# The last lot of an expert layer: gate and up expert by expert, down by column halves

## The chip, the cores and the metric

One core of a Trainium2 chip runs the whole program. The metric is the device time in microseconds (us) of that core. The times below are of separate executions; the profile is of one more.

## The reference

A decoder trunk of two layers for 256 positions of width 1024, all in fp32. Each layer has a mixer (attention of two kinds side by side) and then a mixture of experts, both with a norm ahead and a residual add behind; a last norm follows. Only the experts matter here (routing shortened):

```
# 32 experts in 4 groups; each token takes 2 experts of one group, with weights `combine`
h = silu(einsum('nd,edf->nef', x, w_gate)) * einsum('nd,edf->nef', x, w_up)   # d 1024, f 256
h = h * combine[..., None]
y = einsum('nef,efd->nd', h, w_down)
```

An expert's gate, up and down matrices are 1 MB each, so the weights of a layer's experts are 96 MB, and each is read once.

## The kernel before

**Lots.** The experts of a layer are done in 8 lots of 4 (LOTS, LOT). Each expert has 32 slots for tokens (SLOTS), so a lot fills 128 partitions. For each lot TensorE gathers the tokens (`pe_tokens`, with the one-hot matrix `sel`), turns them (`pe_turn_tokens`, into `xg`, k-major), and multiplies gate and up of four experts into bank 0, 32 rows each, as four column groups of the array: for each of 8 slices k of the depth, four matmuls, one per expert, so the first of them waits until all four experts have landed. ScalarE does Silu, VectorE multiplies (`hs`), TensorE turns `hs` (bank 1), VectorE copies it to `hT`, and TensorE multiplies with the down weights into banks 4 and 5 (one for each half of the 1024 columns). ScalarE copies bank 4 to `ys[:, 0]`, VectorE bank 5 to `ys[:, 1]`; TensorE combines each half with `wT` into banks 6 and 7 (two tiles of 128 tokens), and VectorE adds these to `h` (L696). While a lot is in work the tokens of the next are gathered and turned; the last lot has no next.

**Lot 0** is done otherwise (`pe_split_experts`, L731): an expert at a time, with eight matmuls that fall into four column groups by k % 4, into a bank of its own (4 + e); ScalarE copies each bank to SBUF (`part`, L519), and four matmuls with the constant `stack` sum the four groups of each and place them in bank 0.

**Weights.** SP's queue issues all loads in order. The ring has 10 slots of 2 MB. A lot takes six: four with gate and up of one expert (two transfers of 1 MB, L817, one contiguous piece of 8 KB per partition), two with the down weights of a pair of experts (two transfers of 1 MB each, L823, pieces of 4 KB). A slot is loaded again when the matmuls that read it are done (`A.room`). Behind the last lot of layer 0 stand the weight columns of layer 1's mixer (L858), behind that of layer 1 the final gain (L885), on the same queue.

**Branches.** Every engine reads the number of rounds ahead of the last lot (more than one if an expert got over 32 tokens; with these inputs it is one). The last lot is written into both arms of the branch.

**Code.** All matmuls of the experts are issued from one helper, so they are L705 in the profile; the other mixer matmuls are L1349. A matmul of fp32 appears as two instructions.

Of the kernel before, what the change touches and what calls it, by code (L numbers as in the profile page):

```python
# [27 lines left out]
P = 128  # L28
T = 256
TT = T // P  # L30
# [186 lines left out]
def trunk(nc, x, stream, kvb, router_w, params, table, consts, onehot, masks, w_gate, w_up, w_down, out, at):  # L217
    ctx = ExitStack()
    with ctx:
# [289 lines left out]
        def act_lots(act, q, it0, some):  # L509
            for g in some:  # L510
                if g == 0:
                    act_tokens(act, q, it0)
                act_lot(act, q, g, it0 + g)

        def act_lot(act, q, g, it):
            if q in main and g == 0:
                for e in range(LOT):
                    A.spent(act, q.key(0, e))
                    nc.scalar.activation(part[e], bank[4 + e][:, :], ACT.Copy).then_inc(sem("part_ready"), 1)  # L519
                act.wait_ge(sem("summed"), q.l + 1)  # L520
            else:
                q.up_done(act, g, it)
# [148 lines left out]
        def dve_lots(dve, V, q, it0, some):  # L671

            for g in some:
# [14 lines left out]
                if g + 2 < LOTS:  # L688
                    pick(dve, V, q, it + 2)
                q.down_done(dve, g, it)  # L690
                V.tensor_copy(ys[:, 1, :], bank[5][:, :]).then_inc(q.y1_ready, 1)
                for hf in range(2):
                    for tt in range(TT):
                        dve.wait_ge(q.combined, it * 4 + (2 * hf + tt + 1))
                        dst = h[:, tt, hf * HALF:(hf + 1) * HALF]
                        V.tensor_tensor(dst, dst, bank[6 + tt][:, :], ALU.add).then_inc(q.added, 1)  # L696
# [33 lines left out]

        def pe_split_experts(pe, q, it):  # L731

            for hf in range(2):
                pe.wait_ge(q.x_ready, it * 2 + hf + 1)
            for e in range(LOT):
                q.landed(pe, 0, e, it)
                w = q.weights(0, e).rearrange("p (w k f) -> p k w f", w=2, k=KD)
                for k in range(KD):
                    cg = SLOTS * (k % 4)
                    ins = mm_(bank[4 + e][cg:cg + SLOTS, :].rearrange("p (w f) -> p w f", w=2),  # L740
                              xg[:, k, e * SLOTS:(e + 1) * SLOTS], w[:, k], k < 4, k >= 4)
                q.used(ins, 0, e)
            for e in range(LOT):
                pe.wait_ge(sem("part_ready"), q.l * LOT + e + 1)
                ins = mm_(bank[0][e * SLOTS:(e + 1) * SLOTS, :], c("stack"), part[e], True, True)
            ins.then_inc(sem("summed"), 1)

        def pe_lots(pe, q, it0, some):

            for g in some:  # L750
                it = it0 + g
                if g == 0:
                    pe_tokens(pe, q, it0)
                    pe_turn_tokens(pe, q, it0)
                if q in main and g == 0:
                    pe_split_experts(pe, q, it)
                else:
# [21 lines left out]

                pe.wait_ge(q.h_ready, it + 1)  # L780
                downs = []
                for pair in range(LOT // 2):
# [15 lines left out]
                for hf in range(2):  # L798
                    pe.wait_ge((q.y0_ready, q.y1_ready)[hf], it + 1)
                    for tt in range(TT):  # L800
                        if hf:
                            pe.wait_ge(q.added, it * 4 + (tt + 1))
                        mm_(bank[6 + tt][:, :], wT[:, g % 2, tt * P:(tt + 1) * P], ys[:, hf, :], True, True)\
                            .then_inc(q.combined, 1)

# [4 lines left out]
        def _(sp):  # L810
            def expert(l, slot, g, j, landed):

                if j < LOT:
                    half = slot.rearrange("p (w n) -> p w n", w=2)
                    for w, src in enumerate((w_gate, w_up)):
                        one = src[l, g * LOT + j:g * LOT + j + 1].rearrange("e (p k) f -> p (e k f)", k=KD)
                        sp.dma_start(half[:, w, :], one).then_inc(landed, 16)  # L817
                else:
                    half = slot.rearrange("p (e j n) -> p e j n", e=2, j=2)
# [5 lines left out]
            def expert_loads(l):  # L825

                for i in range(ITEMS):
# [3 lines left out]
                    if i < ARENA and (s in (5, 6, 7, 8) or l == 0 and s == 9):  # L831
                        B.read(sp, ("o", l, HEADS - 1))
                    expert(l, A.slot(key), i // FIRST, i % FIRST, A.landed[s])

# [892 lines left out]
```

## Time and profile before

| | us |
|---|---|
| three runs | 729.5, 733.37, 733.96 (median 733.37) |
| the profiled execution, whole | 733.42 |
| its span, first to last instruction | 731.3 |
| TensorE busy (matmul) | 617.6 (84% of the span) |
| VectorE / ScalarE busy | 264.1 / 127.2 |
| DMA, SP's queue: share of 16 engines over the span | 78.3% |
| mean granted TensorE clock | 0.926 of full |

The span is what the profile's rows are counted in; the profiled execution took 2.1 us more than its span. Shares of busy time are means over stages with different limits: the mixers are work of TensorE, the expert stages move 96 MB each.

### The profile page before, as it was taken

The page shows a single profiled execution, that of the slowest core. Times are in us where ns is not written, and L with a number is a line of the kernel's source. Part 1 is how long each engine was busy: PE and PEld are TensorE (multiplying, and loading weights), DVE is VectorE, ACT ScalarE, POOL GpSimd, SP SyncE. Part 2 cuts the span into 40 slices and gives each one's busy share as a digit, 9 for nine tenths or more (in the row PEclk, how much of TensorE's full clock was granted, in tenths as well). Part 3 has the DMA queues.
Part 4 walks back from the last instruction along what each step waited for, and adds up shares of the span by engine and source line. Part 5 has one row for each costly group of instructions (what it writes and reads, how often), then busy time and mean ns, then how long its engine had stood idle before and what let it go on. Part 6 is the DMA issues. An engine that isn't in the chain of part 4 may idle for free.

```text
span 731.3 us, 8286 instructions
## 1 busy us (share of the span) xinstructions
PE 617.6 (84%) x3302; PEld 318.4 (44%) x3302; DVE 264.1 (36%) x743; ACT 127.2 (17%) x294; POOL 13.7 (2%) x16
## 2 busy tenths in 40 slices
PE   5979899799989659696999999997999895785964
PEld 3858645443333223131684875445433341331321
DVE  2244732643445043130310524526344540513204
ACT  2032632221001001010301422313301010100102
POOL 1140000000000000000000000000000000000000
PEclk9989999899999888797999999998999998977978
DMA  9991509879999999999993332379599999999991
GB/s 340 426 362 20 230 29 415 360 300 418 416 414 421 415 418 418 414 421 414 421 371 116 116 115 116 117 281 407 229 423 414 416 419 414 421 414 417 418 400 71
DMA packets 41519, 240.74 MB, mean 329 GB/s; under 512 B 3872, under 2 KB 4368, under 8 KB 23296
## 3 DMA queue, kind: packets, MB, share of 16 engines
q1 hardware_dynamic: 39296, 233.11, 78.3%
q0 software_dynamic: 1792, 6.62, 2.6%
q8 instruction: 31, 0.51, 0.3%
q10 hardware_dynamic: 384, 0.37, 0.2%
q14 instruction: 16, 0.13, 0.1%
HBM read 239.01 MB, written 4.51 MB: 333 GB/s over the span
## 4 chain that ended last, share of the span: by engine, by line
PE 56%; DMA 22%; SPq 14%; DVE 5%; issue 2%; ACT 1%; DVEq 0%; ACTq 0%
PE bank L1349 31%; DMA ring<-in_up 21%; PE bank L705 21%; SPq L817 10%; SPq L823 4%; PE bank L1360 1%; DMA con<-in_consts 1%; PE bank L727 1%; PE bank L1536 1%; ACT scratch L506 0%; PE bank L1538 0%; PE bank L1537 0%; DVE uT L668 0%; DVE u L1113 0%; DVE scratch L554 0%
## 5 line engine op out<-in xcount | busy, mean ns | idle before, releaser
L705 PE MATMUL bank<-ring,uT 128*32 128x512 f32 x1024 | 136.7, 693 | 68.3 <-DMA ring<-in_up 66.3
L705 PEld LDWEIGHTS bank<-ring,uT 128*32 128x32 f32 x1024 | 40.5, 125 | 161.9 <-issue 159.4
L1349 PE MATMUL bank<-uT,ring 128*128 128x256 f32 x400 | 92.5, 390 | 1.5 <-DVE ring L1104 1.2
L1349 PEld LDWEIGHTS bank<-uT,ring 128*128 128x128 f32 x400 | 76.9, 195 | 14.7 <-DVE ring L1104 2.5
L680 DVE TENSOR_TENSOR silhs<-silhs,bank 128x256 f32<-128x256 f32 x16 | 6.7, 421 | 200.8 <-ACT silhs L523 200.8
L705 PE MATMUL bank<-u,sel 128*128 128x512 f32 x128 | 62.3, 631 | 5.2 <-DVE sel L643 5.2
L705 PE MATMUL bank<-uT,wT 128*128 128x512 f32 x128 | 63.0, 615 | 0.2
L705 PE MATMUL bank<-ring,hT 128*32 128x512 f32 x512 | 58.2, 595 | 1.0 <-DVE hT L684 1.0
L1349 PE MATMUL bank<-ring,u 128*128 128x512 f32 x128 | 57.8, 599 | 0.0
L523 ACT ACTIVATE silhs<-bank 128x256 f32<-128x256 f32 x16 | 6.1, 383 | 259.6 <-PE bank L705 259.6
L696 DVE TENSOR_TENSOR h<-h,bank 128x512 f32<-128x512 f32 x64 | 44.0, 688 | 16.3 <-PE bank L705 16.3
L705 PEld LDWEIGHTS bank<-u,sel 128*128 128x128 f32 x128 | 24.3, 200 | 41.9 <-issue 41.9
L705 PEld LDWEIGHTS bank<-uT,wT 128*128 128x128 f32 x128 | 21.4, 188 | 42.1 <-issue 34.1
L1349 PEld LDWEIGHTS bank<-ring,u 128*128 128x128 f32 x128 | 23.3, 190 | 26.3 <-issue 26.2
L1349 PE MATMUL bank<-ring 128*64 128x256 f32 (+5 forms) x256 | 30.8, 341 | 3.1 <-DVE ring L1180 1.1
L1349 PE MATMUL bank<-ring,uT 128*128 128x512 f32 (+1 forms) x96 | 32.1, 489 | 0.0
L705 PEld LDWEIGHTS bank<-ring,hT 128*32 128x32 f32 x512 | 15.0, 109 | 32.6 <-issue 31.1
L1349 PEld LDWEIGHTS bank<-ring 128*64 128x64 f32 (+2 forms) x256 | 21.6, 161 | 16.0 <-issue 11.3
L506 ACT ACTIVATE scratch<-bank 128x512 f32<-128x512 f32 x16 | 16.9, 1058 | 62.6 <-PE bank L705 62.6
L1260 DVE TENSOR_TENSOR h<-h,bank 128x512 f32<-128x512 f32 x16 | 11.0, 688 | 44.7 <-PE bank L1349 44.6
L1225 DVE CUSTOM_DVE_ANT_0 ring<-bank,ring 128x256 f32<-128x256 f32 (+1 forms) x48 | 15.2, 354 | 30.8 <-PE bank L1349 30.8
L658 DVE COPY scratch<-bank 128x512 f32<-128x512 f32 x16 | 16.6, 1037 | 17.0 <-PE bank L705 17.0
(158 smaller groups left out, 537.5 us busy)
## 6 DMA issues: line engine op xcount, KB each, us to landing
ring<-in_gate SPq DMA_DIRECT2D x64, 1024.0 KB, 19.4
ring<-in_up SPq DMA_DIRECT2D x64, 1024.0 KB, 20.0
ring<-in_down SPq DMA_DIRECT2D x64, 1024.0 KB, 22.8
ring<-in_stream SPq DMA_DIRECT2D x12, 2048.0 KB, 26.8
bias_rows<-short_rows POOLq DMA_DIRECT2D x2, 1536.0 KB, 26.5
ring<-in_stream SPq DMA_DIRECT2D x2, 1024.0 KB, 8.9
ring<-bias_rows POOLq DMA_DIRECT2D x2, 1024.0 KB, 15.1
h<-in_x SPq DMA_DIRECT2D x2, 512.0 KB, 4.7
```

Of the source, the lines that this page charges most:

```text
L506: nc.scalar.activation(by_depth(1), bank[3][:, :].rearrange("s (d k) -> s d k", k=KD), ACT.Copy).then_inc(q.xt1_ready, 1)
L658: V.tensor_copy(by_depth(0), bank[2][:, :].rearrange("s (d k) -> s d k", k=KD)).then_inc(q.xt0_ready, 1)
L696: V.tensor_tensor(dst, dst, bank[6 + tt][:, :], ALU.add).then_inc(q.added, 1)
L705: return nc.tensor.matmul(o, lhsT, rhs, start=start, stop=stop, **kw)
L727: ins = nc.tensor.transpose(bank[2 + hf][:, k * P:(k + 1) * P], xt[:, (4 * hf + k) * P:(4 * hf + k + 1) * P], ident)
L817: sp.dma_start(half[:, w, :], one).then_inc(landed, 16)
L823: sp.dma_start(half[:, e], one).then_inc(landed, 16)
L1225: ins = V.tensor_tensor_reduce(wts[:, j, c0:c1], src[:, c0:c1], add[:, c0:c1], scale, -3e38, ALU.add, ALU.max, nm[:, j, 8 + seg:9 + seg])
L1260: ins = V.tensor_tensor(dst, dst, src[:, :], ALU.add)
L1349: return carry(nc.tensor.matmul(o, lhsT, rhs, start=start, stop=stop, **kw))
L1360: ins = carry(nc.tensor.transpose(o[:, j * P:(j + 1) * P], src, ident))
L1536: nc.tensor.transpose(o[:, 0:P], w[:, T:BLK], ident)
```

## The change

Three things change, all in the last lot of a layer's main round. `pe_split_experts`, with its copies by ScalarE and its stacking sum, now serves the last lot as well as lot 0; experts 2 and 3 first wait until the lot before has added its second half, since they use banks 6 and 7. The down weights are loaded by column halves of all four experts in place of all columns of pairs of experts. They are multiplied and combined one half after the other: TensorE multiplies half 0, waits for its copy, combines it, and then does half 1; VectorE adds half 0 before it copies half 1.

```diff
+        def by_expert(q, g):
+            return q in main and g in (0, LOTS - 1)
+        def by_column(q, g):
+            return q in main and g == LOTS - 1
+        def split_lots(q, g):
+            return 2 * q.l + (g > 0)
         def act_lot(act, q, g, it):
-            if q in main and g == 0:
+            if by_expert(q, g):
                 for e in range(LOT):
-                    A.spent(act, q.key(0, e))
+                    A.spent(act, q.key(g, e))
                     nc.scalar.activation(part[e], bank[4 + e][:, :], ACT.Copy).then_inc(sem("part_ready"), 1)
-                act.wait_ge(sem("summed"), q.l + 1)
+                act.wait_ge(sem("summed"), split_lots(q, g) + 1)
...
-                q.down_done(dve, g, it)
-                V.tensor_copy(ys[:, 1, :], bank[5][:, :]).then_inc(q.y1_ready, 1)
                 for hf in range(2):
+                    if hf == by_column(q, g):
+                        q.down_done(dve, g, it)
+                        V.tensor_copy(ys[:, 1, :], bank[5][:, :]).then_inc(q.y1_ready, 1)
                     for tt in range(TT):
                         dve.wait_ge(q.combined, it * 4 + (2 * hf + tt + 1))
...
-        def pe_split_experts(pe, q, it):
+        def pe_split_experts(pe, q, g, it):
...
             for e in range(LOT):
-                q.landed(pe, 0, e, it)
+                if g and e >= 2:
+                    pe.wait_ge(q.added, (it - 1) * 4 + (e + 1))
+                q.landed(pe, g, e, it)
...
+        def pe_combine(pe, q, g, it, hf):
+            pe.wait_ge((q.y0_ready, q.y1_ready)[hf], it + 1)
+            for tt in range(TT):
+                if hf:
+                    pe.wait_ge(q.added, it * 4 + (tt + 1))
+                mm_(bank[6 + tt][:, :], wT[:, g % 2, tt * P:(tt + 1) * P], ys[:, hf, :], True, True)\
+                    .then_inc(q.combined, 1)
...
                 pe.wait_ge(q.h_ready, it + 1)
+                if by_column(q, g):
+                    for hf in range(2):
+                        q.landed(pe, g, LOT + hf, it)
+                        down = q.weights(g, LOT + hf).rearrange("p (e j n) -> p e j n", e=LOT, j=2)
+                        for j in range(2):
+                            for e in range(LOT):
+                                ce = e * SLOTS
+                                ins = mm_(bank[4 + hf][ce:ce + SLOTS, :], hT[:, j, ce:ce + SLOTS], down[:, e, j, :],
+                                          j == 0, j == 1)
+                                if hf == 1 and j == 0 and e == 0:
+                                    q.used(ins, g, LOT)
+                        if hf == 0:
+                            ins.then_inc(q.y_done, 1)
+                            pe.wait_ge(q.w_ready, it + 1)
+                        else:
+                            q.used(ins, g, LOT + 1)
+                        pe_combine(pe, q, g, it, hf)
+                    continue
...
+                elif one_half:
+                    quarter = slot.rearrange("p (w e n) -> p w e n", w=2, n=HALF)
+                    for w in range(2):
+                        i, n = g * LOT + 2 * w, (j - LOT) * HALF
+                        two = w_down[l, i:i + 2, :, n:n + HALF].rearrange("e (j p) d -> p (e j) d", p=P)
+                        sp.dma_start(quarter[:, w], two).then_inc(landed, 16)
                 else:
                     half = slot.rearrange("p (e j n) -> p e j n", e=2, j=2)
```

The other lots keep the old order; their combining moves into `pe_combine` unchanged.

## Rows read from the trace of the kernel before

**Rows 1.** The page's slices: GB/s moved in each fortieth of the span.

```profile
GB/s 340 426 362 20 230 29 415 360 300 418 416 414 421 415 418 418 414 421 414 421 371 116 116 115 116 117 281 407 229 423 414 416 419 414 421 414 417 418 400 71
```

**Rows 2.** The chain of waits, layer 0's end, then layer 1's: start, us, what.

```profile
308.61 25.86 DMA ring<-in_up
...
334.70 10.04 PE bank L705 x64
...
352.18 1.97 PE bank L705 x4
...
354.17 0.70 DVE h L696
...
722.99 0.70 DVE h L696
```

**Rows 3.** The timeline, 314 to 351: start, us, engine, line, operation, out<-in.

```profile
314.08 12.05 SPq L823 DMA_DIRECT2D ring<-in_down  x4
...
323.51 3.95 PE L705 MATMUL bank<-uT,wT 128*128 128x512 f32 x8
...
327.47 17.96 SPq L858 DMA_DIRECT2D ring<-in_stream  x6
...
344.76 0.38 ACT L523 ACTIVATE silhs<-bank 128x256 f32<-128x256 f32 x1 [22.24 <-PE bank L705]
...
346.61 3.64 PE L705 MATMUL bank<-ring,hT 128*32 128x512 f32 x32 [0.52 <-DVE hT L684]
...
348.60 0.60 ACT L527 ACTIVATE uT<-bank 128x512 f32<-128x512 f32 x1 [3.45 <-PE bank L705]
...
350.34 0.69 DVE L691 COPY uT<-bank 128x512 f32<-128x512 f32 x1 [3.79 <-PE bank L705]
```

**Rows 4.** Line L823 by short windows: down transfers of the last lots, issue and landing.

```profile
L823 SPq DMA_DIRECT2D ring<-in_down x2: 379/1648/2917, 314.1 to 314.5; - x2
...
DMA to landing us min/median/max: 23.0/24.6/26.2
...
L823 SPq DMA_DIRECT2D ring<-in_down x1: 4314/4314/4314, 321.8 to 321.8; - x1
...
DMA to landing us min/median/max: 24.0/24.0/24.0
...
L823 SPq DMA_DIRECT2D ring<-in_down x1: 3997/3997/3997, 690.8 to 690.8; - x1
...
DMA to landing us min/median/max: 23.7/23.7/23.7
```

**Rows 5.** The timeline of lot 0 of layer 0, where experts are split already.

```profile
147.80 7.07 PE L705 MATMUL bank<-ring,uT 128*32 128x512 f32 x64 [0.99 <-DVE uT L668]
...
149.78 0.60 ACT L519 ACTIVATE uT<-bank 128x512 f32<-128x512 f32 x1 [4.18 <-PE bank L705]
...
155.13 1.49 PE L705 MATMUL bank<-scratch,con 128*32 128x512 f32 x3
...
155.54 1.28 ACT L523 ACT_TABLE_LOAD   x1
```

**Rows 6.** DMA queues (packets, MB, share) in 316:333, 304.5:313.5 and 2:14.

```profile
q1 hardware_dynamic: 983, 7.03, 100.0%
...
q1 hardware_dynamic: 919, 3.72, 103.3%
...
q10 hardware_dynamic: 384, 0.37, 12.4%
```

**Rows 7.** Line L858, its first transfer, issued at 327.5: time to landing.

```profile
DMA to landing us min/median/max: 23.2/23.2/23.2
```

**Rows 8.** Short windows: busy time of each engine, granted clock (PEclk), DMA share, GB/s.

```profile
330.00:330.50 0.50, 0.00 (x0) 0.00 (x0) 0.00 (x0) 0.00 (x0) 0.00 (x0) 0.75 0.91 377
135.00:136.00 1.00, 0.82 (x7) 0.85 (x7) 0.90 (x11) 0.20 (x1) 0.00 (x0) 0.84 1.02 426
```

**Rows 9.** The timeline of TensorE ahead of layer 0's experts.

```profile
135.18 1.43 PE L1349 MATMUL bank<-mem,con 128*128 128x64 f32 x8 [2.45 <-DVE mem L572]
```

More of the change, by code:

```diff
@@ L735, in pe_split_experts @@
             for e in range(LOT):
-                q.landed(pe, 0, e, it)
-                w = q.weights(0, e).rearrange("p (w k f) -> p k w f", w=2, k=KD)
+                if g and e >= 2:
+                    pe.wait_ge(q.added, (it - 1) * 4 + (e + 1))
+                q.landed(pe, g, e, it)
+                w = q.weights(g, e).rearrange("p (w k f) -> p k w f", w=2, k=KD)
                 for k in range(KD):
@@ L741, in pe_split_experts @@
                               xg[:, k, e * SLOTS:(e + 1) * SLOTS], w[:, k], k < 4, k >= 4)
-                q.used(ins, 0, e)
+                q.used(ins, g, e)
             for e in range(LOT):
-                pe.wait_ge(sem("part_ready"), q.l * LOT + e + 1)
+                pe.wait_ge(sem("part_ready"), split_lots(q, g) * LOT + e + 1)
                 ins = mm_(bank[0][e * SLOTS:(e + 1) * SLOTS, :], c("stack"), part[e], True, True)
             ins.then_inc(sem("summed"), 1)
+        def pe_combine(pe, q, g, it, hf):
[5 more added lines that the diff above has]
+                    .then_inc(q.combined, 1)
         def pe_lots(pe, q, it0, some):
@@ L754, in pe_lots @@
                     pe_turn_tokens(pe, q, it0)
-                if q in main and g == 0:
-                    pe_split_experts(pe, q, it)
+                if by_expert(q, g):
+                    pe_split_experts(pe, q, g, it)
                 else:
@@ L798, in pe_lots @@
                 for hf in range(2):
[L799 to L804, printed above, removed]
+                    pe_combine(pe, q, g, it, hf)
         block = ctx.enter_context(nc.Block())
@@ L810, in _, with expert @@
         def _(sp):
-            def expert(l, slot, g, j, landed):
+            def expert(l, slot, g, j, landed, one_half=False):
                 if j < LOT:
@@ L832, in expert_loads @@
                         B.read(sp, ("o", l, HEADS - 1))
-                    expert(l, A.slot(key), i // FIRST, i % FIRST, A.landed[s])
+                    g = i // FIRST
+                    expert(l, A.slot(key), g, i % FIRST, A.landed[s], by_column(main[l], g))
             def more_rounds(l):
```

## Prediction

> **What bounds the kernel now.** I read three views in this order. The page's slices first: through the two expert stages the core moves about 415 GB/s, slice after slice, and nothing in between comes near it [rows 1]. Then the chain of waits: in every lot from the third on it runs through the landing of the last gate/up tile. For the last lot of layer 0 the up tile of its fourth expert is issued at 308.61, lands 25.86 later (334.47), and TensorE, which had been idle, starts at 334.70, 0.23 behind the landing [rows 2]. So ahead of that landing nothing that an engine does faster can help; the layer's end is what follows it. Last the timeline of that tail [rows 3]: 10.04 us of gate/up matmuls [rows 2], Silu at 344.76, down matmuls from 346.61, the copies of ys, the combining matmuls, the copy of y1 at 350.34; by the chain the last add starts at 354.17 and takes 0.70, so the layer ends at 354.87, 20.4 us behind the landing. In layer 1 the last add ends at 722.99 + 0.70 = 723.69 [rows 2].
>
> The decisive thing lies beside this chain: when do the down weights land? They are issued behind gate and up. In layer 0 the first of the four 1 MB transfers lands at 314.1 + 23.0 = 337.1, the second at 314.5 + 26.2 = 340.7, the fourth at 321.8 + 24.0 = 345.8 [rows 4]; in layer 1 the fourth lands at 690.8 + 23.7 = 714.5 [rows 4]. The down matmuls now start at 346.61 for want of hT, only 0.8 us behind their weights. So the tail is compute on top of a second landing 0.8 us below it. Whatever shortens the compute by more than that meets the landing.
>
> **Part 1, gate and up by expert.** Removed: 32 matmuls that begin when all four experts are there. Added: eight matmuls per expert as each lands, four copies by ScalarE, four stacking matmuls, and waits on added, part_ready and summed. The kernel does exactly this in lot 0, so the prices are rows: the first copy starts 1.98 behind the start of the matmuls and takes 0.60; the table load right behind the fourth copy starts at 155.54, so that one started at 154.94, 5.16 after the first: 1.72 per expert, and 0.26 from an expert's end to its copy. The stacking ends at 155.13 + 1.49 = 156.62 [rows 5]. From the start of the fourth expert (147.80 + 3 x 1.72 = 152.96) to there is 3.66; Silu can start 0.02 later, call it 3.7. The table load of lot 0 (1.28) follows from the Exp of the router; the last lot stands behind another Silu with only Copy between, and I cost it at nothing; if it came, it would mostly lie in the slack computed below.
>
> TensorE is done with the lot before at 323.51 + 3.95 = 327.46 [rows 3]. An expert's gate and up are 2.1 MB, 5.1 us at 413 GB/s [rows 6]; counted back from 334.5, expert 2 lands at 329.4, 1 and 0 at 324.3 and 319.2. The queue runs 0 and 1 to 330.9, expert 2 to 332.6, then waits 2.1 for expert 3 at 334.7. The wait on added (banks 6 and 7) asks for adds of the lot before, which follow its last matmuls at once, while experts 0 and 1 run: free. Silu: 334.70 + 3.7 = 338.4 instead of 344.76, 6.3 earlier. From Silu to the first down matmul is 346.61 - 344.76 = 1.85 [rows 3], so hT is there at 340.3.
>
> **Part 2, down by column halves.** With pairs of experts as now, part 1 would be worth little: the downs would start at 345.8 + 0.24 = 346.0 instead of 346.6. The new layout lets the first half start when two transfers have landed: 340.7 + 0.24 = 340.9. Half 0 then: y0 copy 348.60 - 346.61 = 1.99 behind the start, 0.60 long [rows 3]; it is combined behind that copy, no longer beside half 1. The start of combining stands 0.07 behind a copy, as the downs behind that of hT; from there to the end of the second add I take 2.69 (354.17 + 0.70 - 352.18), of which TensorE works 1.97 [rows 2]. Half 0 is thus added by 340.9 + 1.99 + 0.60 + 0.07 + 2.69 = 346.2, and TensorE is free at 345.5. The new wait for y0_ready ahead of half 1's matmuls idles TensorE by about 0.9; what is queued behind it is half 1, whose weights are not there yet. VectorE's new order (half 0's adds ahead of the copy of y1) costs nothing for the same reason: y1 is wanted at about 348.4.
>
> Half 1 starts at L + 0.24, L being the landing of the fourth transfer. Then 1.99 to the y1 copy, 0.69 for it [rows 3], 0.07, 2.69: the last add ends at L + 5.68.
>
> **How L moves.** The down transfers keep their bytes, but their contiguous pieces in memory shrink from 4 KB to 2 KB, 512 packets per MB for 256. No row has 2 KB packets. Nearest: 7.03 MB of gate/up in 983 packets over 17 us at 100.0% of 16 engines is 277 ns for 7.15 KB; 3.72 MB of mostly down in 919 packets over 9 us at 103.3% is 162 ns for 4.05 KB [rows 6]. A line through both gives 11.8 ns a packet plus 37.1 ns per KB, so 2.05 KB costs 88 ns for the 164 of twice the size: over the 64 extra packets of each engine +0.8 us on the whole 4.19 MB. But their throughput is the same, 413 GB/s in both: +0. The far row is the first us of the kernel, 384 packets of 0.96 KB on average at 62 ns (12.4% of 12 us x 16) [rows 6]: a line from it to the 4 KB row gives 97 ns, +2.0 us. I take +0.4, between the two readings of the nearest rows, and keep 0 and 2.0. The Trainium skill ("DMA: Bandwidth & Descriptors", Why small descriptors are slow) has about 3 extra cycles per packet beside one per 32 bytes, which by an estimate from that page is 67 for 64 against 131 for 128, 2.3% or 0.24 us here; the rows neither show nor exclude it.
>
> SP is held longer at the downs (it waits for room in the rings, 12.05 for four already [rows 3]); behind it stand only the next layer's columns. The first of them lands at 327.5 + 23.2 = 350.7 now [rows 7], L + 4.9; with L later by 0.4 that is 351.1, and the first projection matmul wants it at 351.9 + 2.7. From there on layer 1's mixer is bound by TensorE and its expert loads wait for slots that TensorE frees, so layer 0's gain travels on whole.
>
> **The sum.** Layer 0: L = 346.2, end 351.9 for 354.87: -3.0. Layer 1: L = 714.9, end 720.6 for 723.69: -3.1. The profiled execution took 733.42 in all (span 731.3 plus 2.1 around it), which is the median of the three runs (733.37) to 0.01%. 733.4 - 6.1 = **727.3**.
>
> **Slack of the compute path.** Half 1 starts at 346.4; TensorE could start it at 340.3 + 1.99 + 0.60 + 0.07 + 1.97 = 344.9 if nothing but hT held it, and at 345.5 behind half 0's landing. So 0.9 to 1.5 us of lateness upstream are free. Two things may use it. One: TensorE must branch at the lot's start (the last lot stands in both arms of the branch on the rounds); now 7 us of waiting hide this. SP's branch stands between the end of its downs (314.08 + 12.05 = 326.13) and 327.47, 1.34 [rows 3]; as much on TensorE leaves the wait for expert 3 at 0.8, no cost. Two: the clock.
>
> **Rivals.**
> (a) The clock falls in the new 2.1 us gap. Now it falls to its lower level (1.2 of 2.4 GHz) at about 330.2, with the engine idle since 327.46 [rows 8]; but a shorter wait, 2.45, ending at 135.18 [rows 9], was also followed by a fall, with small matmuls running again [rows 8]. At the lower level expert 3 and the stacking take twice their time, 1.7 + 0.9 more, so that hT comes at about 343, half 0 is combined by 347.5, and half 1 starts 1.1 late: 727.3 + 2.2 = 729.5. Against: three experts run back to back right ahead of the gap. The Trainium skill ("TensorE: Matmul & The Clock Gate", HAM oscillation) tells of a kernel that waits for DMA ahead of each tile and meets every tile cold; by that rule (a) would be the time. Today's wait of 7.2 us agrees with it, the new one is much shorter. I give (a) 0.15.
> (b) Slower than before: the 2 KB packets. It decides when the fourth transfer lands 3.0 + 0.4 = 3.4 us later than now, i.e. when the four take 14.7 instead of 11.3 us. If bytes moved at the far row's pace (62 ns for 0.96 KB, so 132 ns for 2 KB) the four would take 128 x 132 = 16.9 us for the 10.5 of 4 KB packets: L + 6.4, +3.0 per layer, 739.4. For: it is a measured pace of small packets. Against: those write to main memory and run beside other queues. 0.06. A milder form, +2.0, gives 727.3 + 3.2 = 730.5; 0.12.
> (c) The landing is earlier than I think. In the tail the four downs take 11.3 us where 4.19 MB at 413 GB/s take 10.15; if what holds them back is gone, and 2 KB costs nothing, L is 344.6, 1.6 earlier, and as much in layer 1: 724.1. 0.14.
> (d) The edit doesn't do what it says: half 0's transfers don't land ahead of half 1's. They are issued in order on the queue whose order the landings above keep; 0.03, and then 732.
>
> **How the numbers follow.** Forecast 0.50; its own range 726 to 729. The range must leave out (b) at its worst and (d), and holds (c) and the sum of +2.0 and a part of (a): 724.0 to 731.5. One per cent (7.3 us) is about what a measurement can tell here; the three runs differ by 0.6%. Faster by over 1% means below 726.1: (c), and the low edge of the forecast, 0.27. Slower by over 1%: the hard form of (b), 0.06. Within: 0.67.
>
> **What would show it.** Silu of the last lot at about 338.4; four ScalarE copies there, the last at 336.7; down matmuls in two bursts, from 340.9 and from 346.4, with TensorE idle between; half 0's adds before the copy of y1; the fourth down landing 11.7 behind the last up; the last add 5.7 behind that landing; the same in layer 1. I am wrong if the chain of waits still goes through the last up tile and TensorE to the end, if the granted clock in 334 to 338 is 0.5, or if the downs' packets take over 100 ns.

## The result, and the profile after

| us | before | after |
|---|---|---|
| runs made together, 20 each: median (lowest to highest) | 731.31 (728.84 to 734.19) | 733.84 (732.45 to 737.89) |
| ratio after/before, 95% interval | | 1.0047 (1.0028 to 1.0066) |
| the profiled execution: whole, span | 733.42, 731.3 | 733.67, 731.6 |
| mean granted TensorE clock | 0.926 | 0.944 |

The change costs 0.47%, 3.4 us (2.0 to 4.8). The forecast was 727.3, which is 0.8% below the profiled execution of the old kernel, with a range of 724.0 to 731.5; the measured median lies above the range. The line numbers moved: the matmuls L705 are L718, the Silu L523 is L535, the down loads of the last lot L823 are L860, the last adds L696 are L709.

The two profiled executions differ by only 0.25 us, and that misleads. The executions of both kernels fall into two groups some 4 us apart (before: 728.8 to 730.2 and 732.4 to 734.2; after: 732.5 to 733.9 and 735.3 to 737.9), and the profiled one is of the upper group before and of the lower group after. A measure that does not depend on this is the time from the first gathering matmul of a layer's experts to the last add of the layer, called the stage below. For both layers together it is 431.2 us in the profile before and 435.6 after. Two more traces of the old kernel give 432.2 and 431.9, three more of the new one 435.9, 435.5 and 435.8 (e8, e13 to e16 below). So the whole loss lies in the expert stages: +3.9 us on the means. In the first pair of traces a quicker mixer hid it: the first gathering matmul starts at 139.19 before and at 135.56 after.

The chain of waits of the new kernel at the end of layer 0 (start, us, what):

```profile
322.01 1.96 PE bank L718 x4
323.97 6.02 issue
329.99 5.34 PE bank L718 x21
335.32 0.42 issue
335.75 5.45 PE bank L718 x46
...
341.22 0.61 ACT scratch L531
...
342.95 0.39 ACT silhs L535
...
344.80 1.97 PE bank L718 x16
...
346.79 0.61 ACT uT L539
...
347.54 3.85 PE bank L718 x20
...
351.41 0.70 DVE uT L705
...
352.16 2.00 PE bank L718 x4
...
354.18 0.70 DVE h L709
```

No DMA stands in this stretch, where [rows 2] had the up tile: no landing decides the end here. "issue" is time in which the engine waits for nothing that the profile shows. Between the last matmul of lot 6 (323.97) and the first of lot 7 (329.99) lie 6.02 us of it, though experts 0 and 1 have landed by 323.97. In the old kernel the same matmuls followed 7.2 us of waiting for the up tile. Layer 1, from its chain:

```profile
694.07 1.96 PE bank L718 x4
696.02 5.71 issue
701.73 10.26 PE bank L718 x72
...
713.86 1.97 PE bank L718 x16
...
723.23 0.70 DVE h L709
```

Layer 1 has the stop of 5.71, and none behind its first 21 matmuls.

What the idle time did to the clock in layer 0, in short windows (busy of PE, PEld, DVE, ACT, POOL; PEclk; DMA share; GB/s):

```profile
328.00:330.00 2.00, 0.01 (x3) 0.04 (x4) 0.00 (x0) 0.00 (x0) 0.00 (x0) 0.79 1.00 402
330.00:332.00 2.00, 2.00 (x12) 0.64 (x16) 0.00 (x0) 0.00 (x0) 0.00 (x0) 0.50 1.00 387
334.00:335.00 1.00, 1.00 (x5) 0.00 (x0) 0.00 (x0) 0.28 (x1) 0.00 (x0) 0.50 1.04 367
336.00:337.00 1.00, 1.00 (x12) 0.28 (x8) 0.00 (x0) 0.00 (x0) 0.00 (x0) 1.00 1.05 383
```

The lot starts at the lower level, 1.2 GHz, and the first 21 matmuls take 5.34 us (0.25 each), the next 46 take 5.45 (0.12 each). The four experts, 6.9 us at 1.72 each, take 11.2 with the second stop of 0.42. They end at 341.2 instead of the forecast 336.4; Silu is at 342.95, not 338.4. In layer 1 the clock is back sooner:

```profile
703.00:704.00 1.00, 1.00 (x8) 0.22 (x4) 0.00 (x0) 0.00 (x0) 0.00 (x0) 0.50 1.04 389
705.00:706.00 1.00, 1.00 (x16) 0.28 (x11) 0.00 (x0) 0.60 (x1) 0.00 (x0) 1.00 1.08 385
```

So the layers differ. From the last up tile's landing (331.98 and 704.11) to the end of the last add it is 22.9 us in layer 0 and 19.8 in layer 1, against 20.4 and 20.6 before.

The last transfer of down weights of each layer (line L860; first the issue, then the time to landing), for [rows 4]:

```profile
L860 SPq DMA_DIRECT2D ring<-in_down x2: 3188/6064/8939, 319.3 to 328.3; - x2
...
DMA to landing us min/median/max: 15.7/18.6/21.5
```

```profile
L860 SPq DMA_DIRECT2D ring<-in_down x1: 2983/2983/2983, 700.6 to 700.6; - x1
...
DMA to landing us min/median/max: 15.3/15.3/15.3
```

It lands at 328.3 + 15.7 = 344.0 and at 700.6 + 15.3 = 715.9. The last up tile is there at 332.0 and 704.1: 12.0 and 11.8 for the four, where the old kernel has 11.3 and 11.4. While only down weights move, SP's queue shows (packets, MB, share of 16 engines; 336 to 340 after, then 338.5 to 342.5 before):

```profile
q1 hardware_dynamic: 769, 1.53, 104.0%
```

```profile
q1 hardware_dynamic: 419, 1.67, 104.0%
```

That is 4 x 16 x 1.04 / 769 = 87 ns a packet of 2 KB (forecast 88), and 382 GB/s, where pieces of 4 KB move 417. The page's slices, each 18 us long, are too coarse to show it.

### The profile page after: what moved, and what is told of

Its sections match the earlier page's. It is cut to its first block, busy times and chain, and to the rows that moved or that the text cites. A ratio compares the mean times of both kernels' runs of the same rounds, so it can differ in the third digit from the quotient of the medians.

```text
span 731.6 us, 8328 instructions
## 1 busy us (share of the span) xinstructions
PE 612.9 (84%) x3318; PEld 314.4 (43%) x3318; DVE 264.0 (36%) x743; ACT 132.0 (18%) x302; POOL 13.7 (2%) x16
## 4 chain that ended last, share of the span: by engine, by line
PE 63%; DMA 15%; SPq 13%; DVE 5%; issue 4%; ACT 1%; DVEq 0%; ACTq 0%
PE bank L1393 31%; PE bank L718 28%; DMA ring<-in_up 14%; SPq L854 7%; SPq L866 5%; PE bank L740 1%; PE bank L1404 1%; DMA con<-in_consts 1%; PE bank L1580 1%; PE bank L1582 0%; PE bank L1581 0%; DVE uT L680 0%; DVE u L1157 0%; DVE scratch L566 0%; PE bank L799 0%
## 5 line engine op out<-in xcount | busy, mean ns | idle before, releaser
L718 PE MATMUL bank<-ring,uT 128*32 128x512 f32 x1024 | 130.0, 660 | 69.8 <-DMA ring<-in_up 55.6
L718 PEld LDWEIGHTS bank<-ring,uT 128*32 128x32 f32 x1024 | 37.5, 120 | 159.3 <-issue 156.9
L1393 PE MATMUL bank<-uT,ring 128*128 128x256 f32 x400 | 89.7, 381 | 1.5 <-DVE ring L1148 1.2
L1393 PEld LDWEIGHTS bank<-uT,ring 128*128 128x128 f32 x400 | 75.0, 190 | 13.2 <-DVE ring L1148 1.9
L718 PE MATMUL bank<-u,sel 128*128 128x512 f32 x128 | 65.0, 654 | 5.2 <-DVE sel L655 5.2
L718 PE MATMUL bank<-uT,wT 128*128 128x512 f32 x128 | 63.0, 615 | 3.4 <-DVE uT L705 1.6
L718 PE MATMUL bank<-ring,hT 128*32 128x512 f32 x512 | 58.7, 596 | 1.0 <-DVE hT L696 1.0
L709 DVE TENSOR_TENSOR h<-h,bank 128x512 f32<-128x512 f32 x64 | 44.0, 687 | 25.2 <-PE bank L718 25.2
L535 ACT ACTIVATE silhs<-bank 128x256 f32<-128x256 f32 x16 | 6.1, 384 | 215.1 <-PE bank L718 215.1
L718 PEld LDWEIGHTS bank<-u,sel 128*128 128x128 f32 x128 | 25.2, 207 | 43.4 <-issue 43.4
L718 PEld LDWEIGHTS bank<-uT,wT 128*128 128x128 f32 x128 | 21.4, 188 | 45.5 <-issue 35.1
L1393 PEld LDWEIGHTS bank<-ring,u 128*128 128x128 f32 x128 | 23.3, 190 | 26.3 <-issue 26.2
L718 PEld LDWEIGHTS bank<-ring,hT 128*32 128x32 f32 x512 | 14.8, 109 | 32.9 <-issue 31.4
L1393 PEld LDWEIGHTS bank<-ring 128*64 128x64 f32 (+2 forms) x256 | 21.6, 161 | 16.0 <-issue 11.2
## 6 DMA issues: line engine op xcount, KB each, us to landing
ring<-in_gate SPq DMA_DIRECT2D x64, 1024.0 KB, 19.4
ring<-in_stream SPq DMA_DIRECT2D x12, 2048.0 KB, 22.9
```

The lines of the kernel that those rows point to most:

```text
L718: return nc.tensor.matmul(o, lhsT, rhs, start=start, stop=stop, **kw)
L1393: return carry(nc.tensor.matmul(o, lhsT, rhs, start=start, stop=stop, **kw))
```

## Experiments

U is the landing of the last up tile, L that of the fourth down transfer, hT the start of the first down matmul, E the end of the last add, all of a layer's last lot, in us. A pair is layer 0 / layer 1, a range is over both layers and all traces. "Stage" is the time from the first gathering matmul to E, both layers added. "Ratio" is the time over that of the kernel before, run on the same chip. The runs e1 to e3 and e5 to e12 are edits of the changed kernel; e4 is one of the old kernel.

| | stage | L-U | hT-U | E-L | E-U | ratio (95%) |
|---|---|---|---|---|---|---|
| before, three traces | 431.2, 432.2, 431.9 | 11.3-11.4 | 11.4-12.4 | 8.4-9.2 | 19.7-20.6 | |
| changed, four traces | 435.6, 435.9, 435.5, 435.8 | 11.5-12.2 | 9.2-13.6 | 7.5-11.9 | 19.2-23.7 | 1.0047 (1.0028-1.0066) |
| e1 | 426.7 | 10.8/10.5 | 5.7/5.7 | 5.5/5.5 | 16.2/16.0 | 0.9963 (0.9944-0.9982) |
| e2 | 432.3 | 11.3/11.3 | 12.7/11.4 | 9.7/8.4 | 21.0/19.7 | 1.0054 (1.0032-1.0076) |
| e3 | 434.2 | 11.9/11.8 | 12.0/10.8 | 10.2/9.1 | 22.1/20.9 | 1.0043 (1.0028-1.0059) |
| e4 | 434.1 | 10.2/10.1 | 11.6/12.2 | 9.7/10.3 | 19.9/20.4 | 1.0042 (1.0021-1.0062) |
| e5 | 427.7 | 11.7/11.6 | 7.3/6.4 | 5.7/6.4 | 17.4/18.0 | 0.9933 (0.9906-0.9960) |
| e6 | 427.9 | 11.7/11.7 | 7.4/6.5 | 5.8/6.4 | 17.4/18.1 | one time, 727.09 |
| e7 | 436.5 | 10.2/10.2 | 10.3/10.3 | 11.3/9.7 | 21.5/19.9 | 1.0045 (1.0024-1.0065) |
| e8 (the change again) | 435.9 | 12.2/11.5 | 13.2/9.2 | 11.0/7.7 | 23.2/19.2 | 1.0046 (1.0024-1.0068) |
| e9 | 426.7 | 11.8/11.7 | 6.5/6.5 | 6.4/6.5 | 18.1/18.2 | 1.0008 (0.9987-1.0030) |
| e10 | 426.2 | 11.8/11.7 | 6.5/6.5 | 5.5/6.5 | 17.2/18.1 | 1.0089 (1.0057-1.0122) |
| e11 (e1 again) | 426.4 | 10.7/10.6 | 5.7/5.7 | 5.5/5.5 | 16.2/16.1 | 0.9970 (0.9947-0.9993) |
| e12 | 427.0 | 10.7/11.7 | 7.0/7.1 | 6.3/5.5 | 17.0/17.2 | 0.9931 (0.9904-0.9958) |

**e1: TensorE branches a lot earlier.** Lots 6 and 7 both stand in the arms; the jump falls where TensorE waits for lot 6's weights anyway.

```diff
-                pe_lots(pe, main[l], LOTS * l, range(LOTS - 1))
+                pe_lots(pe, main[l], LOTS * l, range(LOTS - 2))
                 pe.wait_ge(sem("rounds_known"), l + 1)
...
-                    pe_lots(pe, main[l], LOTS * l, range(LOTS - 1, LOTS))
+                    pe_lots(pe, main[l], LOTS * l, range(LOTS - 2, LOTS))
```

> The changed kernel, with TensorE's branch on the number of rounds moved one lot forward: lots 6 and 7 now both stand in the arms. Theory A (after its branch TensorE has no instructions for about 6 us, 6.02 and 5.71 in the trace, which the wait for weights hid in lot 6's place and in the old last lot): the idle time moves ahead of lot 6, where TensorE waits 7 to 8 us for weights anyway. The last lot then starts right behind lot 6, Silu comes 3.7 to 4.0 us behind the last up tile instead of 10.7 and 7.7, and the last add about 5.7 us behind the landing of the last down transfer (17.5 behind the last up tile, against 22.9 and 19.8 in the changed kernel and 20.4 and 20.6 in the one before). Ratio to the kernel before 0.990 to 0.993. Theory B (the loss is the serial order of the two column halves, 1.8 us per layer in the trace, or the 2 KB packets): the branch moves nothing at the end, ratio stays at 1.003 to 1.006.

Its timeline, the tail of layer 0 (start, us, engine, line, operation, idle before and what ended it):

```profile
325.04 5.36 PE L718 MATMUL bank<-ring,uT 128*32 128x512 f32 x48
...
332.86 1.92 PE L718 MATMUL bank<-ring,uT 128*32 128x512 f32 x16 [2.46 <-DMA ring<-in_up]
...
336.57 0.38 ACT L535 ACTIVATE silhs<-bank 128x256 f32<-128x256 f32 x1 [1.14 <-PE bank L718]
...
338.42 1.92 PE L718 MATMUL bank<-ring,hT 128*32 128x512 f32 x16 [0.52 <-DVE hT L696]
...
343.51 1.92 PE L718 MATMUL bank<-ring,hT 128*32 128x512 f32 x16 [0.41 <-DMA ring<-in_down]
```

This is the tail that the prediction drew. Three experts run back to back behind lot 6, and the fourth waits 2.46 (forecast 2.1). Silu comes 3.9 behind the up tile (forecast 3.7, plus 0.2). The down matmuls come in two bursts, the second released by its landing, and E is 5.5 behind L (forecast 5.7). The clock is 1.00 in 331 to 332, inside the wait. What was a stop before lot 7 lies now under the wait for lot 6's weights:

```profile
301.57 4.30 PE L718 MATMUL bank<-ring,uT 128*32 128x512 f32 x21 [6.72 <-DMA ring<-in_up]
306.38 5.34 PE L718 MATMUL bank<-ring,uT 128*32 128x512 f32 x43 [0.50 <-issue]
```

Only the second, small stop behind the first 21 matmuls stays, now in lot 6. Moving one branch turned a loss into a gain, though a smaller one than expected: 0.9963 for 0.990 to 0.993. **e11** is the same kernel on another chip, beside e9 and e10:

> The first run's kernel again beside the two others: ratio 0.994 to 0.998, the last add 5.7 us behind the landing of the last down transfer in both layers.

Gap, tail and sign came out again, and the ratio is in its range.

**e2: gate and up by expert alone**, the downs by pairs as before (`by_column` returns False).

> The changed kernel with the down weights loaded, multiplied and combined as before; gate and up of the last lot stay split by expert. From hT to the last add this takes 8.26 us (both layers before) for 10.07 (both layers after). Theory A (branch): hT still comes 12.8 us behind the last up tile in layer 0, and 9.8 in layer 1, where the downs then wait for their weights at 11.6; ends at 21.1 and 19.9 behind the last up tile for 20.4 and 20.6 before: ratio 0.999 to 1.001. Theory B (the serial order is the whole loss): taking it away leaves the gain of part 1, at most 0.6 us per layer: ratio 0.998. Both have the idle 6 us of TensorE ahead of the last lot in the trace; if it is not there, theory A falls.

**e3: the downs by columns alone** (`by_expert` is g == 0 only, `split_lots` is the layer).

> The changed kernel with gate and up of the last lot as before (all four experts together); the down weights stay in column halves. TensorE's idle time behind the branch is hidden by the wait for the last up tile, as before. hT comes 12.1 us behind the last up tile as before, behind all down weights, so the halves' order is pure cost: 10.07 us for 8.26 from hT to the last add. Theory A and B both: +1.8 us per layer, ratio 1.004 to 1.006. If it is 1.000, the 1.8 us are not what the order costs; if it is over 1.008, the 2 KB packets cost more than the 0.4 to 0.7 us that the landings show.

In e2 6.15 and 5.54 us of "issue" stand ahead of lot 7, as in the full change: they come with part 1. Its ratio, 1.0054, is above what either theory gave (0.999 to 1.001, or 0.998). E3 has the old wait for the up tile, so it shows what part 2 costs where hT, not the landing, is last. Its chain:

```profile
342.45 1.97 PE bank L718 x16
...
345.19 3.85 PE bank L718 x20
...
351.83 0.70 DVE h L709
```

From hT's first matmul to the last add 352.53 - 342.45 = 10.1 us, and the same in the full change (354.88 - 344.80), where the old order, with the two halves side by side, took 354.87 - 346.61 = 8.3 [rows 2, 3]. Stacking one half behind the other costs 1.8 us per layer if both are late. The ratio of e3 agrees with its stage (+2.4 us to the mean of before, 3.1 by the ratio); e2's does not (+0.5 against 3.9, at least 2.3), though its profiled execution (731.12) is itself 3.4 us below its median.

**e4: the kernel before with e1's earlier branch.**

> The kernel before, with TensorE's branch one lot earlier and nothing else. Theory A: the fetch of instructions is hidden behind the wait for weights in either place; ratio 0.999 to 1.001, and the waits of TensorE for the last up tile stay 7 to 8 us in lots 6 and 7. If it is faster or slower by more, moving the branch does something of its own that has to be taken off the first run.

I expected nothing, as the old kernel hides the jump in its 7.2 us. It lost 3.1 us. Its tails behind U are those of before; the stage is 2.3 longer, since U itself comes later against the start of the stage, while L-U shrinks to 10.2. The same short L-U is in e7, and nearly in e1. So an earlier branch costs something upstream. A likely reason is that TensorE stops while it holds ring slots that SP wants; no run shows through which slot.

**e5: no branch on TensorE at all**, and no read of the rounds; this leaves out further rounds, which these inputs don't need. **e6: the read stays, the branch goes** (the edit shown).

```diff
                 pe_lots(pe, main[l], LOTS * l, range(LOTS - 1))
                 pe.wait_ge(sem("rounds_known"), l + 1)
                 r_end = pe.value_load(nrounds[0:1, 0:1], min_val=1, max_val=ROUNDS)
-                with pe.If(r_end > 1):
...
-                with pe.Else():
-                    pe_lots(pe, main[l], LOTS * l, range(LOTS - 1, LOTS))
+                pe_lots(pe, main[l], LOTS * l, range(LOTS - 1, LOTS))
```

> The changed kernel with TensorE's program for the experts written straight on: lots 0 to 7, then the next layer, no read of the number of rounds and no branch. It leaves out TensorE's part of further rounds, which these inputs don't need. Theory A (behind a taken branch TensorE waits about 6 us for its instructions, which come by DMA through engines that are busy with weights): no idle time marked issue between lots 6 and 7, last add about 5.7 us behind the landing of the last down transfer in both layers, as in the first run; and since no instructions are fetched anew ahead of the last up tile, it is 1 us per layer quicker than the first run or equal to it: ratio to the kernel before 0.986 to 0.993. Theory B (the idle 6 us is something else, e.g. a wait on a semaphore that the trace can't name): it is still there.

> As the fifth run (no branch on TensorE, further rounds left out), but TensorE still waits for and reads the number of rounds from SBUF ahead of lot 7. Theory A (the jump costs the time): idle time between lots 6 and 7 under 2 us. Rival (the read of a register from SBUF holds the sequencer): 5 us or more, as in the changed kernel. Time 720 to 728.

E6's timeline of TensorE:

```profile
321.14 3.95 PE L718 MATMUL bank<-uT,wT 128*128 128x512 f32 x8
325.03 5.36 PE L718 MATMUL bank<-ring,uT 128*32 128x512 f32 x48
333.57 3.60 PE L718 MATMUL bank<-ring,uT 128*32 128x512 f32 x16 [3.19 <-DMA ring<-in_up]
```

Lot 7 follows lot 6 without a gap. The wait and the register read cost nothing; the 6 us come with the branch. Two things are worth reading further. First, the fourth expert takes 3.60 for 1.92: here, behind a wait of 3.19, the clock did fall, as rival (a) had it; in e5 too (2.99, then 3.54; clock 0.50 in 333 to 335). That fall cost little: hT comes 7.3 and 7.4 behind U for e1's 5.7, and E-L is 5.7 and 5.8 for 5.5, so 0.2 to 0.3 us at the end where (a) had 1.1 a layer. The longer E-U (17.4 for 16.2) is mainly L, which lands 11.7 behind U and not 10.8. Second, in layer 1 the clock fell at another place, in a wait of 1.3 us for half 0's weights. In e5:

```profile
704.09 3.44 PE L718 MATMUL bank<-ring,hT 128*32 128x512 f32 x16 [1.26 <-DMA ring<-in_down]
```

These 16 matmuls take 1.92 in e1. Half 1 then starts behind its landing, and E-L is 6.4. The same shows in layer 1 of e6 and e10 and in both layers of e9. The prediction had no such fall.

**e7: e1 with the downs by pairs**: part 2's worth where the jump is covered.

> The first run (TensorE's branch one lot earlier, gate and up by expert) with the down weights loaded, multiplied and combined as before, by pairs of experts. What column halves are worth when hT is early: all downs start 0.24 us behind the fourth landing, and 8.26 us later the layer ends: 8.5 behind that landing for 5.7 in the first run, less 0.5 for its 4 KB packets (fourth down landing 10.2 behind the last up tile for 10.7). So 2.3 us per layer slower than the first run, ratio to the kernel before about 1.003 where the first run has 0.996. If both are equal, the halves bring nothing even with their cover; if the fourth landing comes no earlier, the 0.5 us is not the packets' size.

```profile
320.43 22.62 DMA ring<-in_down
343.05 0.14 issue
343.18 8.46 PE bank L718 x36
```

TensorE, done with gate and up, waits for the pairs, the clock falls (0.50 in 343 to 345), and 36 matmuls take 8.46 where e2's took 5.55. So part 2 is worth E-U 21.5 and 19.9 less 16.2 and 16.0, 4.6 us a layer, or by the ratios 1.0045 against 0.9963, 6 us in all. That is more than the 2.3 per layer expected. The slower matmuls of the trace account for part of it: with half 0 in work, e1 kept its clock there.

**e8: the changed kernel again, on e5's and e7's chip.**

> The changed kernel itself once more, on the chip of these runs, as the pair of the others and for a second trace of it. Both theories: ratio 1.003 to 1.006; TensorE idle by 5.5 to 6.1 us ahead of lot 7 in both layers, granted clock at its lower level when it starts; the last add 20 to 23 us behind the last up tile, depending on when in the fetch the clock comes back.

**e9: the arms swapped.** The common arm comes first in the code and is reached without a jump; the jump over the other arm comes behind the lot.

```diff
-                with pe.If(r_end > 1):
+                with pe.If(r_end < 2):
+                    pe_lots(pe, main[l], LOTS * l, range(LOTS - 1, LOTS))
+                with pe.Else():
                     pe_lots(pe, main[l], LOTS * l, range(LOTS - 1, LOTS))
```

> The changed kernel with the arms of TensorE's branch exchanged: the one that runs comes first and is fallen into, and the jump over the other arm stands behind the last lot's last matmul. Theory A (the jump costs 5.5 to 6 us of waiting for instructions, wherever it is taken): no idle time of that kind ahead of lot 7; in layer 0 it appears behind the last combining matmul, so the next layer's first turn of h starts 5 to 6 us behind that matmul in place of about 3; in layer 1 TensorE has no work behind the lot and it costs nothing. Sum: about -3 in layer 1, -3 plus 3 in layer 0; ratio to the kernel before 0.994 to 0.998. Theory B (the conditional branch costs it even when it is not taken): idle 6 us stay ahead of lot 7, ratio 1.003 to 1.006.

```profile
349.65 1.98 PE L718 MATMUL bank<-uT,wT 128*128 128x512 f32 x4 [0.81 <-DVE uT L705]
356.24 3.65 PE L1404 MATMUL bank<-con,h 128*128 128x128 f32 x16 [4.60 <-issue]
```

Nothing stands ahead of lot 7 any more (it starts at 327.44, when lot 6 ends) and the stage is 5 us shorter than before. The stop is now ahead of the next mixer, 4.60 us: from E to the next layer's first gathering matmul it is 158.3 us, where every kernel without a jump in that stretch has 152.7 to 153.6. Some 5 us gained, some 5 given back: 1.0008, where 0.994 to 0.998 was expected.

**e10: the branch ahead of lot 0.** The rounds are counted ahead of the choice of tokens; the arms hold all eight lots.

> The changed kernel with TensorE's branch ahead of lot 0 of each layer, and VectorE counting the rounds ahead of its first pick (about 0.8 us later for the pick). The jump is taken where few weights are under way. Theory A in its full form (the fetch waits behind weights in the DMA engines): the wait of TensorE is well under 6 us, 2 to 4; it stands on the path, though, so each layer starts that much later, and gains 1 us at its end because nothing is fetched anew ahead of the last up tile: ratio 0.994 to 1.000. If the wait is 6 us here too, the load of the engines is not what makes it long. From the start of the first gate/up matmul on, the layer should be as short as in the run without any branch.

```profile
141.74 5.43 PE L718 MATMUL bank<-u,sel 128*128 128x512 f32 x8 [9.06 <-issue]
```

The chain has "135.65 6.09 issue" ahead of this row: the selection is ready at 135.6 and TensorE starts 6.09 later, in the worst place there is. The number of rounds, which the branch waits for, is written by 134.6, so the stop may be up to 7.1 us long. It is at least as long as behind lot 6, though SP's queue fills only 63% of the DMA engines' time in 134 to 143, for 102% in 318 to 341 of the changed kernel; that a full queue lengthens it is not shown. The stage is as short as in e9, but each layer starts 6 us later, and the ratio is 1.0089, where 0.994 to 1.000 was expected.

**e12: what the runs point to**: layer 0 as e1, layer 1 as e9, where the jump of the swapped arms falls behind the last lot of all and only the final norm follows.

> The changed kernel with TensorE's branch one lot earlier in layer 0 (as in the first run) and with exchanged arms ahead of lot 7 in layer 1 (as in the ninth), where TensorE has no work behind the jump. Theory A: the first run's gain, plus the 1 us or less that the fetch ahead of the last up tile cost layer 1. Ratio to the kernel before 0.993 to 0.997, layer 1's last add 16.5 to 17.5 us behind its last up tile. If the clock falls between the halves, as in the ninth run's trace, the gain of the second part is lost: ratio as the first run's.

Ratio 0.9931 (0.9904 to 0.9958), median 725.99 against 729.92: it beats both kernels, and its gain, 5.0 us (3.1 to 7.0), comes near the forecast's 6.1. Rival (a) shows in it too: behind waits of 2.60 and 2.87 the fourth expert took 2.42 and 3.33 us for 1.92.

**e13 to e16: two more traces of each kernel.** In the first pair of traces E-U, both layers added, differs by 1.7 us of the 3.4, and the stage's start (first gathering matmul to first gate/up matmul) is 1.3 us longer per layer in the changed kernel.

> The kernel before, unchanged, another trace. If its expert stage starts quickly by itself (a property of the kernel), the time from the first gather matmul to the first gate and up matmul is again 8.4 to 8.7 us in both layers. If that is chance from run to run, it is 9.6 to 10.0 us in one layer or both.

> The changed kernel, unchanged, another trace. If the late start of its expert stage belongs to the kernel, the time from the first gather matmul to the first gate and up matmul is again 9.6 to 10.0 us in both layers. If it is chance, it is 8.4 to 8.7 us in one layer or both.

> The kernel before once more. As for the first look: 8.4 to 8.7 us in both layers if the quick start belongs to the kernel, 9.6 to 10.0 us in one layer or both if it is chance from run to run.

> The changed kernel once more. As for the first look: 9.6 to 10.0 us in both layers if the late start belongs to the kernel, 8.4 to 8.7 us in one layer or both if it is chance from run to run.

The start is chance: 9.8, 9.6 and 9.6, 9.6 in the old kernel, 8.55, 8.55 and 9.9, 9.7 in the new one. Where it is short U comes earlier against the stage's start, and the tail behind U is longer, so that the stage stays the same within 1 us. The tails differ between the kernels: E-U, both layers, is 41.0, 39.4 and 39.6 before and 42.7, 42.5, 45.0 and 42.9 after, on the means 40.0 and 43.3. That is +3.3 us, as the ratio says: 1.1 of it in L-U (22.7 to 23.8) and 2.2 in E-L (17.3 to 19.4). All of it is in layer 0, where the means are 20.0 and 23.3; in layer 1 both are 20.0. Layer 1 has the stop of 5.6 us but no second one, and its clock is back 2.7 to 3.9 us after the lot starts, for 3.7 to 6.0 in layer 0. So in layer 1 the first stop only took back the gain. What layer 0 lost beyond that goes with the second stop and the longer time at the lower clock.

The two traces with the short start in both layers, the first of before and e14, have the longest tails of their kernels; with one of them against one of the others, the first pair showed only 1.7. A trace of the old kernel with the long start, e13, layer 0:

```profile
331.94 8.78 PE L705 MATMUL bank<-ring,uT 128*32 128x512 f32 x64 [8.42 <-DMA ring<-in_up]
...
343.09 3.64 PE L705 MATMUL bank<-ring,hT 128*32 128x512 f32 x32 [0.91 <-DMA ring<-in_down]
```

These 64 matmuls take 8.78, not 10.04 as in [rows 2]: the clock is back at 1.00 at about 335.4, 3.7 us behind the landing of the up tile, where in the trace of [rows 2] it came back at about 340.5, 6.0 us behind it. The down matmuls are then held by their weights. The floor that the prediction put 0.8 us below the tail is here the tail.

## Why the prediction was wrong

**What bounds the kernel**: right. The tail stood on the up tile's landing with the down landing close under it; e13 shows the old kernel on that floor.

**The step that failed is "Slack of the compute path".** It priced TensorE's branch at 1.34 us, from the gap that SP's branch leaves, and found 2.1 us of wait for it, "no cost". It cost 6.02 and 5.71 us (6.09, 5.55, 5.89, 5.66, 6.07, 5.57 in the later traces), 0.4 to 1.2 us more in a second stop in layer 0, and the clock. The 7 us that "now hide this" were named as the cover, but what it costs with the cover gone was taken from another engine's branch. The row of before could only say that it is between nothing and 7.2 us; the upper end would have put hT past the landing and the sum on the other side. By the runs: no branch, no stop (e5, e6); branch elsewhere, stop elsewhere (e9, e10); branch under a wait, and the forecast tail appears (e1, e11). That cause is shown. The Trainium skill ("Runtime: NRT & Kernel Launch", Instruction fetch mechanics) says that a taken branch whose target lies outside the two pages held must first fetch the target's page, of 16 KB, by DMA. The trace agrees: one 16 KB packet on the instruction queue in 327 to 328, inside the stop, and the next in 333 to 334, ahead of the 0.42. In 327 to 328 (packets, MB, share of 16 engines):

```profile
q8 instruction: 1, 0.02, 6.9%
```

In the old kernel the like packet moves in 330 to 331, under the wait; in e9 one moves inside the stop behind the last lot; in e5 none moves from 320 to 341. That it is this fetch which takes the 6 us is argued from its place, not measured by itself: the packet itself takes 1.1 us. The Trainium skill ("Advanced Engine Details and Errata", Control Flow Timing) has about 108 ns for a compare-and-branch; e6 against the change shows 6 us for this one, so that figure can't be the price of a jump that far.

**Part 1**: the sizes were right. 1.72 us an expert and a Silu 3.7 behind the up tile came as 3.9 in e1. In the changed kernel neither counted. In layer 0 hT came 12.8 us behind the up tile, for 5.7 in e1: 7.1 us late. The four experts took 11.2 us for 6.9, which is 4.3 of it, the second stop and the first third of the lot at the lower clock; the other 2.8 are the stop itself, as far as it reached beyond the wait for the fourth expert. So the clock and the second stop together cost more than the part of the first stop that no wait covered.

**Part 2**: E-L was forecast at 5.68 and is 5.5 in e1 and e11. A price was missing: the column order is free only while the landing is last. Where hT is last it takes 10.1 us for 8.3, and in the changed kernel it was, in both layers.

**How L moves**: forecast L-U 11.7, measured 11.5 to 12.2, and 10.5 to 10.8 in e1 where pairs have 10.2 (e7). So 2 KB packets cost 0.3 to 0.6 us a layer, 87 ns each; the choice of +0.4 was close, and rival (b) did not come.

**Rivals**: (a), the clock in a short gap, was given 0.15. Ahead of the fourth expert it came in layer 0 of e5 and e6 and in both layers of e12, behind waits of 2.6 to 3.2 us, and not in e1 and e11, behind waits of 2.5 to 3.0; the length of the wait alone doesn't tell. E11, layer 1:

```profile
690.67 5.36 PE L718 MATMUL bank<-ring,uT 128*32 128x512 f32 x48
699.05 1.92 PE L718 MATMUL bank<-ring,uT 128*32 128x512 f32 x16 [3.02 <-DMA ring<-in_up]
```

The Trainium skill's picture of a kernel that meets each tile cold behind a DMA wait ("TensorE: Matmul & The Clock Gate", HAM oscillation) fits layer 0 of e5 and e6 and not e1. (c) and (d) didn't come: L-U was no shorter than before, and half 0's matmuls in e1 run 5 us ahead of half 1's landing. The slower side that I priced was the packets; the one that came, the jump with its clock, was put at nothing.

**The base**: 733.4 was one execution and a median of three; twenty runs have 731.3. That shifts the forecast to 725.2 and does not explain the miss.

**Open**: the stage lengths of e1, e11 and e2 (-5.1, -5.4, +0.5 us to before) are better than their ratios say (-2.7, -2.2, +3.9), and their profiled executions lie 3.1, 5.1 and 3.4 us below their medians. So the traces show their better executions. Lowest time against lowest, the differences are -4.7, -4.4 and +1.9 us. What the other executions lose, and where e4's 2.3 us arise, was not found.

## What to carry to other kernels

When a change takes away a wait, list everything that sat under it, branches above all, and price each for the engine it is on, with the whole length of the old wait as the upper bound if no row shows it bare. Here a taken branch in TensorE's stream cost 6 us bare. Under a wait for weights no stop showed, though moving it there cost the old kernel 3 us in a way that was not found (e4); put it where the engine waits anyway, or let the common arm come first if nothing urgent follows, and measure. Compare stages between fixed events over several traces, as two spans can agree by chance while the stages differ by 4 us.

## What the runs showed of the hardware

- A branch on TensorE that is taken to the second arm: 5.5 to 6.2 us without an instruction (e2, e8, e14, e16 and the change), 6.1 to 7.1 ahead of lot 0 (e10), 4.6 behind the last lot (e9). In layer 0 a second stop of 0.4 to 1.2 us followed behind the first 21 matmuls, with 16 KB packets on the instruction queue some 6 us apart. The wait and the read of the register ahead of it: nothing (e6).
- The clock after a stop of 6 us: 0.50 when work resumed, back at 1.00 between 2.7 and 6.0 us later (the change, e8, e14, e16).
- The clock in waits for weights: it fell at waits of 2.6 to 3.2 us (e5, e6, e12) and not at others of 2.5 to 3.0 us (e1, e11); it also fell in the wait of 1.3 us for half 0's weights (layer 1 of e5, e6 and e10, both layers of e9), and not in layer 0 of e10, where that wait is 1.3 us too.
- 1 MB transfers with pieces of 2 KB: 87 ns a packet, 382 GB/s; with 4 KB: 159 ns, 417 GB/s.
